# Layer 0's convolution cut into 254 and 258 blocks instead of 256 and 256, and a new order in layer 1's last projection tiles

### What is the reference?

```python
def conformer_conv(a, gate, conv_w, conv_b, ln_g, ln_b):
    u = a * jax.nn.sigmoid(gate)
    u = lax.conv_general_dilated(u, conv_w, ..., padding=[(15, 15)], feature_group_count=512) + conv_b
    return jax.nn.silu(layernorm(u, ln_g, ln_b))          # statistics over the 512 channels of a token

def even_mixer(h, ...):                                   # layer 0
    z = h @ w_in                                          # 1024 -> a, gate, p: 512 each
    ya = conformer_conv(z[..., :512], z[..., 512:1024], ...)
    yb = multiscale_pool(z[..., 1024:], pool_w, pool_scale)   # windows 2, 4, 8, 16; minus the token; 128x128 per group
    return jnp.concatenate([ya, yb], -1) @ w_out

def odd_mixer(h, ...):                                    # layer 1
    z = h @ w_in                                          # -> c, u, v: 512 each
    u, v = gelu(u), gelu(v)
    yc = fourier_mix(c, fourier_w)
    yd = u * (spatial_w @ layernorm(v) + spatial_b)       # in chunks of 128 tokens
    return jnp.concatenate([yc, yd], -1) @ w_out
```

### What was edited?

The halves become 254 and 258 blocks. The first then reads only blocks up to 255, and its convolution waits for four loads of `U` instead of eight. Of VectorE's 28 pooling steps in this stretch 16 stay ahead of the first half's statistics; the other 12 come between the evictions and normalisations of the second half's convolution. Output tiles 8 to 15 now hold two blocks of the second half, so tile 8, and no longer tile 16, waits for the second half; its load is split into two DMAs a channel group. The second half's normalisation runs three or four steps an output tile, ahead of that tile's addition, instead of two behind it. In layer 1 the last four tiles project v two at a time ahead of c.

```diff
+LN1 = ((0, 1, 2, 3), (4, 5, 6), (7, 8, 9), (10, 11, 12), (13, 14, 15), (16, 17, 18))
-VO = (0, 258)
+BLK0, BLKN, VO = (0, 254), (254, 258), (0, 258)
...
# y_load
-        dma(out=B.yTc[hf][:, c], in_=ydr[c * 128:(c + 1) * 128, :, hf * 256:hf * 256 + 256]).then_inc(*E.y_in[c].up(hf))
+        rows = ydr[c * 128:(c + 1) * 128]
+        if hf == 0:
+            dma(out=B.yTc[0][:, c, :, 0:BLKN[0]], in_=rows[:, :, 0:BLKN[0]]).then_inc(*E.y_in[c].up(0))
+        else:
+            dma(out=B.yTc[0][:, c, :, BLKN[0]:256], in_=rows[:, :, BLKN[0]:256]).then_inc(*E.y_in[c].up(1))
+            dma(out=B.yTc[1][:, c], in_=rows[:, :, 256:NB]).then_inc(*E.y_in[c].up(1))
...
# TensorE, conv
-        for tg in range(8):
+        for tg in range(4 * hf, 4 * hf + 4):
             pe.wait_ge(E.u_in[tg], "u")
         for o in range(5):
-            op = mm(ps[:, b, 0:256], lhsT=B.CW[g][:, o, :], rhs=B.U[:, g, hf * 256 + o:hf * 256 + o + 256],
+            op = mm(ps[:, b, 0:n], lhsT=B.CW[g][:, o, :], rhs=B.U[:, g, b0 + o:b0 + o + n],
...
# TensorE, out_proj
-        if l == 0 and t % 16 == 0:
+        if l == 0 and t in (0, 8):
             for c in range(4):
-                pe.wait_ge(E.y_in[c], t // 16)
+                pe.wait_ge(E.y_in[c], t // 8)
...
# TensorE, layer 1's projections (ScalarE's evictions alike); w is the tile, T_ == 8 the last four
+            elif w in (28, 29):
+                for i in range(2):
+                    vproj(2 * w - 28 + i)
+                for i in range(2):
+                    cproj(2 * w - 28 + i)
+            if T_ == 8:
+                uproj(7, j)
...
# VectorE, the loop over the 64 convolutions
-        if i < 34:
-            next(pq, None)
-        if i in (10, 20):
+        if i < 16 or 37 <= i:
             next(pq, None)
...
         if i == 34:
-            for _ in pq:
-                pass
             stat_end(0)
...
+    for _ in pq:
+        pass
     stat_end(1)
     stat_root(1)
...
# VectorE, run_out
+            if l == 0 and t < len(LN1):
+                for i in LN1[t]:
+                    ln_step(1, i)
             out_proj(l, t)
-            if l == 0 and t < 14:
-                ln_step(1, 2 * t)
-                ln_step(1, 2 * t + 1)
...
# VectorE, layer 1
     def gate(t, b):
+        dve.wait_ge(E.gelu, ("u", t // 4, 3))
         dve.wait_ge(E.sgu, t)
```

More of the change, by code:

```diff
@@ L392, in __init__ @@
         self.U = at("U", 149696, [128, NG, NB + 4], BF16)
-        self.vq = [at("vq", o, [128, 256], BF16) for o in (140288, 140800, 106688, 182720)]
+        self.vq = [at("vq", o, [128, BLKN[1]], BF16) for o in (140288, 140832, 106784, 182720)]
         self.w_out0 = at("w_out0", 107520, [128, 8, D], BF16)
         self.w_lo = at("w_lo", 62784, [128, 4, D], BF16)
-        self.stt = [[at("stt", 66560 + hf * 2048 + i * 1024, [128, 256], F32) for i in range(2)] for hf in range(2)]
-        self.t1 = [at("t1", o, [128, 2, 256], F32) for o in [100544 + i * 2048 for i in range(3)] + [70656, 72704]]
+        stt = at("stt", 66496, [128, 2 * NB], F32)
+        self.stt = [[stt[:, 2 * b0 + i * n:2 * b0 + (i + 1) * n] for i in range(2)] for b0, n in zip(BLK0, BLKN)]
+        t1 = at("t1", 70592, [128, 2, 2, BLKN[1]], F32)
+        self.t1 = [at("t1", o, [128, 2, BLKN[1]], F32) for o in (100544, 102624, 104704)] + [t1[:, 0], t1[:, 1]]
         self.yTc = [at("yTc", o, [128, 4, PH, 256], BF16) for o in (123904, 150528)]
@@ L625, in y_load @@
         sp.wait_ge(E.y_out[c], (hf, c))
-        dma(out=B.yTc[hf][:, c], in_=ydr[c * 128:(c + 1) * 128, :, hf * 256:hf * 256 + 256]).then_inc(*E.y_in[c].up(hf))
+        rows = ydr[c * 128:(c + 1) * 128]
[4 more added lines that the diff above has]
+            dma(out=B.yTc[1][:, c], in_=rows[:, :, 256:NB]).then_inc(*E.y_in[c].up(1))
     def ln_step(hf, i):
-        b0, v0 = hf * 256, VO[hf]
+        b0, v0, n = BLK0[hf], VO[hf], BLKN[hf]
         if 5 <= i < 18 and i % 4 == 1:
@@ L633, in ln_step @@
             for p in range(PH):
-                dma(out=ydr.rearrange("(g h) p b -> p h g b", h=16)[p, :, 8 * c:8 * c + 8, b0:b0 + 256],
-                    in_=B.U[p * 16:(p + 1) * 16, 8 * c:8 * c + 8, v0:v0 + 256]).then_inc(*E.y_out[c].up((hf, c)))
+                dma(out=ydr.rearrange("(g h) p b -> p h g b", h=16)[p, :, 8 * c:8 * c + 8, b0:b0 + n],
+                    in_=B.U[p * 16:(p + 1) * 16, 8 * c:8 * c + 8, v0:v0 + n]).then_inc(*E.y_out[c].up((hf, c)))
         if hf == 0 and 8 <= i < 18 and i % 4 == 0:
@@ L1208, in conv @@
         b = cv_bank()
+        n, b0 = BLKN[hf], BLK0[hf]
         pe.wait_ge(E.cw, g)
-        for tg in range(8):
+        for tg in range(4 * hf, 4 * hf + 4):
             pe.wait_ge(E.u_in[tg], "u")
         for o in range(5):
-            op = mm(ps[:, b, 0:256], lhsT=B.CW[g][:, o, :], rhs=B.U[:, g, hf * 256 + o:hf * 256 + o + 256],
+            op = mm(ps[:, b, 0:n], lhsT=B.CW[g][:, o, :], rhs=B.U[:, g, b0 + o:b0 + o + n],
                     start=o == 0, stop=o == 4)
@@ L1230, in conv_stat @@
             pe.wait_ge(E.v_v, (hf, g))
-        mm(ps[:, b, 0:256], lhsT=B.sel[:], rhs=B.U[:, g, VO[hf]:VO[hf] + 256], start=g == 0, stop=g == NG - 1)
+        n = BLKN[hf]
+        mm(ps[:, b, 0:n], lhsT=B.sel[:], rhs=B.U[:, g, VO[hf]:VO[hf] + n], start=g == 0, stop=g == NG - 1)
         pe.wait_ge(E.vq, (hf, g))
-        mm(ps[:, b + 1, 0:256], lhsT=B.sel[:], rhs=B.vq[g % 4][:], start=g == 0, stop=g == NG - 1
+        mm(ps[:, b + 1, 0:n], lhsT=B.sel[:], rhs=B.vq[g % 4][:, 0:n], start=g == 0, stop=g == NG - 1
            ).then_inc(*E.cs.up((hf, g)))
@@ L1513, in pe_program @@
                 tr(2, u)
-            if w < NT:
-                if T_ < 8:
+            if T_ < 8:
+                if w < NT:
                     cproj(w)
[L1517 to L1521, removed]
+                    uproj(T_ - 1, j)
+                    vproj(w)
+            elif w in (28, 29):
[5 more added lines that the diff above has]
+                uproj(7, j)
             if 0 <= w - 4 < NT:
@@ L1674, in conv @@
     def conv(hf, g, b):
-        v = B.U[:, g, VO[hf]:VO[hf] + 256]
+        n = BLKN[hf]
+        v, vq = B.U[:, g, VO[hf]:VO[hf] + n], B.vq[g % 4][:, 0:n]
         if (hf, g) == (0, 0):
@@ L1681, in conv @@
             act.wait_ge(E.cv, (hf, g))
-            activation(out=v, in_=ps[:, b, 0:256], func=AF.Identity, bias=B.evp[:, g, 0:1]
+            activation(out=v, in_=ps[:, b, 0:n], func=AF.Identity, bias=B.evp[:, g, 0:1]
                        ).then_inc(*E.v_a.up((hf, g)))
-            activation(out=B.vq[g % 4][:], in_=ps[:, b, 0:256], func=AF.Square, bias=B.evp[:, g, 0:1]
+            activation(out=vq, in_=ps[:, b, 0:n], func=AF.Square, bias=B.evp[:, g, 0:1]
                        ).then_inc(*E.vq.up((hf, g)))
@@ L1687, in conv @@
             act.wait_ge(E.v_v, (hf, g))
-            activation(out=B.vq[g % 4][:], in_=v, func=AF.Square).then_inc(*E.vq.up((hf, g)))
+            activation(out=vq, in_=v, func=AF.Square).then_inc(*E.vq.up((hf, g)))
     def fold(i, b):
@@ L1699, in stat_end @@
         act.wait_ge(E.cs, (hf, 31))
-        activation(out=mean[:], in_=ps[:, b, 0:256], func=AF.Copy)
-        activation(out=var[:], in_=ps[:, b, 0:256], func=AF.Square).then_inc(*E.mean.up(hf))
+        activation(out=mean[:], in_=ps[:, b, 0:BLKN[hf]], func=AF.Copy)
+        activation(out=var[:], in_=ps[:, b, 0:BLKN[hf]], func=AF.Square).then_inc(*E.mean.up(hf))
     def stat_root(hf):
@@ L1712, in ln_step @@
                 g = 2 * (i - 1) + a
-                activation(out=B.U[:, g, VO[hf]:VO[hf] + 256], in_=B.t1[(i - 1) % 5][:, a, :], func=AF.Silu,
+                activation(out=B.U[:, g, VO[hf]:VO[hf] + BLKN[hf]], in_=B.t1[(i - 1) % 5][:, a, 0:BLKN[hf]], func=AF.Silu,
                            scale=B.evp[:, g, 1:2], bias=B.evp[:, g, 2:3]).then_inc(*E.silu_y.up((hf, g)))
@@ L1906, in act_program @@
                     sq(2, u + 3)
-            if w < NT:
-                if T_ < 8:
+            if T_ < 8:
+                if w < NT:
                     c_out(w)
[L1910 to L1914, removed]
+                    u_gelu(T_ - 1, j)
+                    v_gelu(w)
+            elif w in (28, 29):
+                for i in range(2):
+                    v_gelu(2 * w - 28 + i)
+                for i in range(2):
+                    c_out(2 * w - 28 + i)
+            if T_ == 8:
+                u_gelu(7, j)
             if 0 <= w - 4 < NT:
@@ L2085, in conv_out @@
         dve.wait_ge(E.cv, (1, g))
-        tensor_scalar(out=B.U[:, g, VO[1]:VO[1] + 256], in0=ps[:, b, 0:256], scalar1=B.evp[:, g, 0:1], scalar2=None,
+        tensor_scalar(out=B.U[:, g, VO[1]:VO[1] + BLKN[1]], in0=ps[:, b, 0:BLKN[1]], scalar1=B.evp[:, g, 0:1], scalar2=None,
                       op0=ALU.add).then_inc(*E.v_v.up((1, g)))
@@ L2092, in stat_end @@
         dve.wait_ge(E.mean, hf)
-        tensor_tensor(out=var[:], in0=ps[:, b + 1, 0:256], in1=var[:], op=ALU.subtract).then_inc(*E.var.up(hf))
```

(10 more changed lines are left out.)

### Where does the old version spend its time?

The page is one execution under the profiler, slowest core; times in us unless marked ns, Lnnn a source line. Parts: engine busy times, 40 slices in busy tenths (PEclk is TensorE's granted clock), DMA queues, the critical chain, the costliest instruction groups (busy, mean ns, idle before and its releaser), DMA issues.

```text
span 2635.8 us, 33403 instructions; the slowest of 8 cores (2611.9 to 2635.8 us)
## 1 busy us (share of the span) xinstructions
PE 2409.8 (91%) x12232; PEld 1136.0 (43%) x12232; DVE 1694.1 (64%) x2765; ACT 1001.0 (38%) x1836; POOL 592.9 (22%) x826
## 2 busy tenths in 40 slices
PE   4998678798999999999999989979899999999998
PEld 2444433333434434444444438434344444444443
DVE  2479863677567657556648987357756766665664
ACT  3554720342144234224326635034324424533441
POOL 3345000521131022021028980023210001001001
PEclk9999889899999999999999999989999999999999
DMA  8997599988785777677598644978666465556345
GB/s 181 202 193 123 126 264 316 214 191 228 242 221 193 258 211 256 215 241 235 195 262 207 165 116 120 306 260 171 156 253 221 169 235 197 193 193 237 141 170 194
DMA packets 236035, 545.36 MB, mean 207 GB/s; under 512 B 26464, under 2 KB 154720, under 8 KB 228320
## 3 DMA queue, kind: packets, MB, share of 16 engines
q1 hardware_dynamic: 164624, 495.46, 57.1%
q0 software_dynamic: 71248, 47.76, 13.7%
HBM read 450.65 MB, written 140.25 MB: 224 GB/s over the span
## 4 chain that ended last, share of the span: by engine, by line
PE 68%; DVE 14%; DMA 9%; issue 2%; POOL 2%; SPq 2%; ACT 1%; DVEq 0%; ACTq 0%; POOLq 0%
PE ps L173 68%; DVE sb_G L173 5%; DVE sb_X L173 4%; SPq L183 2%; DMA xres<-sb_X 2%; DMA xres<-sb_xo 2%; DVE sb_Wt L173 1%; DMA sb_w_in<-ev_w_in 1%; DVE sb_hTs L173 1%; DVE sb_hb L173 1%; DMA sb_xin<-xres 1%; DVE sb_slot L173 1%; DMA sb_slot<-wds 1%; POOL sb_vrs L173 1%; DMA ydr<-sb_U 1%
## 5 line engine op out<-in xcount | busy, mean ns | idle before, releaser
L173 PE MATMUL ps<-sb_hTs,sb_slot 128*128 128x512 bf16 x4592 | 1030.1, 383 | 61.6 <-DVE sb_X L173 28.4
L173 DVE TENSOR_TENSOR sb_X<-sb_X,ps 128x512 f32<-128x512 f32 x752 | 508.1, 685 | 597.2 <-PE ps L173 581.3
L173 PEld LDWEIGHTS ps<-sb_hTs,sb_slot 128*128 128x128 bf16 x4592 | 445.1, 99 | 641.0 <-issue 58.2
L173 ACT ACTIVATE sb_X<-ps 128x512 f32<-128x512 f32 x616 | 367.2, 596 | 598.2 <-PE ps L173 581.9
L173 PE MATMUL ps<-sb_slot,sb_G 128*128 128x512 bf16 x2464 | 549.5, 382 | 10.7 <-DVE sb_X L173 6.7
L173 PEld LDWEIGHTS ps<-sb_slot,sb_G 128*128 128x128 bf16 x2464 | 239.8, 98 | 295.2 <-DVE sb_X L173 9.2
L173 POOL TENSOR_SCALAR sb_rs<-sb_ss 128x1 f32<-128x1 f32 x128 | 48.3, 377 | 1163.7 <-ACT sb_hb L173 982.3
L173 PE MATMUL ps<-sb_hT,sb_w_in 128*128 128x512 bf16 x1024 | 236.0, 383 | 17.1 <-DMA sb_w_in<-ev_w_in 8.4
L173 DVE TENSOR_TENSOR sb_G<-sb_X 128x512 bf16<-128x512 f32 x264 | 188.9, 715 | 9.1
L173 DVE TENSOR_TENSOR sb_G<-sb_G 128x512 bf16<-128x512 bf16 (+1 forms) x372 | 177.5, 478 | 12.6
L173 DVE SCALAR_TENSOR_TENSOR sb_hb<-sb_xin,sb_rs,sb_gain 128x1024 bf16<-128x1024 f32 x112 | 150.8, 1347 | 44.8 <-POOL sb_rs L173 44.8
(11 more groups left out here) (119 smaller groups left out, 2283.3 us busy)
## 6 DMA issues: line engine op xcount, KB each, us to landing
sb_slot<-gud SPq DMA_DIRECT2D x130, 896.0 KB, 7.3
sb_slot<-wds SPq DMA_DIRECT2D x56, 1408.0 KB, 8.2
sb_xin<-xres SPq DMA_DIRECT2D x80, 512.0 KB, 5.9
xres<-sb_xo SPq DMA_DIRECT2D x64, 512.0 KB, 8.7
sb_X<-xres SPq DMA_DIRECT2D x64, 512.0 KB, 9.9
sb_xin<-x SPq DMA_DIRECT2D x32, 512.0 KB, 6.3
sb_xo<-x SPq DMA_DIRECT2D x32, 512.0 KB, 9.7
xres<-sb_X SPq DMA_DIRECT2D x32, 512.0 KB, 11.7
```

Of the source, the lines that this page charges most:

```text
L173: op = operation(*args, **kw)
```

### What were the times without the change?

| | |
|---|---|
| median of 3 runs | 2647.06 us (2639.0 to 2696.65) |
| the profiled execution's own time | 2637.25 us |
| its span on the slowest core | 2635.8 us |
| cores, spans | 2611.9 to 2635.8 us |
| TensorE busy in matmuls | 2409.8 us, 91% |
| VectorE busy | 1694.1 us, 64% |
| ScalarE busy | 1001.0 us, 38% |
| GpSimd busy | 592.9 us, 22% |
| chain that ended last | TensorE 68%, VectorE 14%, DMA 9% |

### Did it help?

The edit cost 1.2% of the run time.

The changed kernel takes 2673.24 us (median; 2671.41 to 2775.08), the kernel before beside it 2643.68. The ratio is 1.0119, 95% interval 1.0102 to 1.0136: about 31 us slower, where 11 were forecast; 2673 lies just above the forecast range of 2634 to 2672.

The account below looks back on a forecast made before the run. VectorE, busy 19.49 of 20 us from 290 to 310, was taken to bound the changed stretch. Layer 0 loses 3 + 11 = 14 us, layer 1 gains 3, net 11 slower: 2657 us, range 2634 to 2672 (8 chances in 10).

Parts of the forecast that it names:

- The wait for U is swallowed: TensorE, layer 0: the 3.7 us wait for U goes, gain likely swallowed in the following 4.3 us wait for weights.
- The longest eviction wait, 6.6 us, goes: TensorE, layer 0: its 6.6 us eviction wait goes, as the statistics no longer stand behind the pooling starting at 266.75.
- The moved pooling delays the first half: VectorE, layer 0: 17 us of pooling moved; first half's normalisation starts 6.6 us earlier, ends about 10 later.
- Tile 0 starts 3 us later: Layer 0: output tile 0 starts some 3 us later (0 to 6), the queue of stores having hidden some before.
- Tile 8 waits about 20 us, begins near 401: 11 us lost: Layer 0: tile 8 waits some 20 us for the second half, against tile 16's 9.1 before; counted 11 us slower.
- Layer 1 gains 3 us: Layer 1's tail: waits for GpSimd's v shrink, 3 us gained of some 8, with GpSimd's own pace unchanged.
- The way to end not slower: Stores set tile 0, 5 us earlier; tile 8 waits under 10 us; layer 1 returns 8: 2636 us, no chance given.

### Why was the prediction right in direction and wrong in size?

The main cause of the 31 us: the second half of the convolution's output, which tile 16 used to need, is needed by tile 8, and it comes back 62.1 us after tile 0 (median over the cores), when tiles 0 to 7 are long done. TensorE waits 27.56 us there, where it waited 9.13 before tile 16, and from 390 to 417 hardly any compute engine works. With the halves alone put back to 256 and 256 the kernel took 1.0037 times the time before instead of 1.0119: 22 of the 31 us. These 22 are two things. With halves of 256 and 256 but tile 8 made to wait the kernel took 1.0073 times the time before, so the wait as such costs about 9.5 us and the sizes of 254 and 258, which bring the second half back later, about 12. The moved pooling is the rest: put back alone it gave 1.0080, 10 us less; with both put back 0.9999.

- **The wait for U is swallowed.** Right. It went (3.7 to nothing), the wait for the output weights behind it grew from 4.3 to 11.4, and the matmul behind that wait started at 262.19 instead of 261.82.
- **The longest eviction wait, 6.6 us, goes.** Right for that wait, the longest is now 3.7 us; but with the pooling among the second half's evictions TensorE's waits for evictions grew in all, from 11.1 to 15.9 us.
- **The moved pooling delays the first half.** The forecast had VectorE idle from 267 to 277 and the first half's normalisation start 6.6 us earlier and end 10 later. The idle time (9.83) and the start (6 earlier) came so; the end was 6 to 8 us later.
- **Tile 0 starts 3 us later.** Mis-sized: 12 us (343.5 to 355.4, medians over the cores). The sum looked at VectorE and the queue of stores alone. It missed that the DMA queue's program has the loads of the residual between the first half's stores and its loads back, and that the first of them waits for the pooling's end, now at 314.1: 10.8 us of waiting for the queue, and the first half's first load at 315.17 instead of 305.26. With the pooling put back alone that wait was gone and tile 0 started at 349.4, so the pooling makes half of the 12 us. About 3 more go with the halves (346.0 with both put back), a term that the sum did not have; the rest is open. With the residual's loads moved behind the first half's, which also takes their traffic out of this stretch, tile 0 started at 345.8. Yet the kernel's time was not told from the changed kernel's (1.0100, interval 1.0077 to 1.0123, which holds 1.0119), as tile 8 came no earlier; tile 0 alone is not what the end hangs on.
- **Tile 8 waits about 20 us, begins near 401: 11 us lost.** This is the step that failed by most: the halves cost 22 us. Tile 8 began at 417.41 after 27.56 us. The forecast put the loads 41 us and tile 8 54 us behind tile 0 (347). Nearly that was measured, 41.4 and 51.9, when tile 8 was made to wait but the halves stayed 256 and 256, with rows of 512 bytes. With 254 and 258 it was 48.0 and 62.1: the stores' rows of 508 and 516 bytes and the four loads of two blocks, for which the sum has no term, delay tile 8 by 5.9 and 4.3 us. Stores in 512-byte rows, with the two-block loads kept, gave 56.2. The other part of the miss is tile 0's.
- The Trainium skill, DMA: Bandwidth & Descriptors, section "How a descriptor splits into AXI transactions", says that a descriptor which does not start on a 256-byte boundary is read from the boundary below its start, and that the bytes fetched ahead of the start are not used but still cost transfer beats. A row of 516 bytes that starts at byte 508 of its 1024 would touch three pieces of 256 bytes and one of 512 at byte 512 two, an estimate from that section, which tells of reading and is taken here to hold for a store's rows too. The trace agrees in direction: 7.6 us to landing against 4.2 with 512-byte rows in the same program. But the start is not all of it: the first half's rows of 508 bytes, which start at byte 0, took 4.8 us where 512-byte rows took 3.6 (medians over the cores). And the other traffic counts as well: in the kernel before, among more loads and stores of the residual, the second half's 512-byte rows took 7.0. No run here shows how much is the start's and how much the length's.
- **Layer 1 gains 3 us.** Wrong in sign. From the start of the projection to the Fourier part it took 214.0 us instead of 212.4 (medians over the cores), and 214.1 with layer 1's order as the only change: some 2 us more, which the kernel's time does not tell from none (1.0010, interval 0.9995 to 1.0026). GpSimd's pace stayed, as forecast, but the step that v earlier feeds it earlier failed: v's statistics stand in VectorE's program behind a gating that TensorE now reaches later, so GpSimd waits 2.5 and 2.6 us for them where it waited 3.5 once.
- **The way to end not slower** needed the stores, not VectorE, to set tile 0, and tile 8 to wait under 10 us. The queue did set much of tile 0, but later, not earlier; the second condition was never near.

Summed by the runs, each added to the one ahead: layer 1's order 1.0010, the new normalisation schedule 0.9999, the moved pooling 1.0037, tile 8's wait 1.0073, the sizes 1.0119. The first two are not told from 1; the last three steps are about 10, 9.5 and 12 us, each uncertain by 6 to 8. With the halves and the pooling put back the wait of 9.1 us before tile 16 was gone too, yet no time was gained: VectorE's additions then waited 38 to 50 us for the residual's loads, against 3 to 13 before.

### What carries over to other kernels?

When a cut between two pieces is moved so that the first piece can start sooner, ask which consumer now straddles the cut: here two blocks of 258 made eight tiles of 3.45 us wait that had covered the second piece's way back. A transfer of two blocks may take as long to land as one of 256 (5.1 and 5.5 us in the changed kernel), and rows a few bytes off 512 were not free here: price them on the path that ends last. Before moving work to later on one engine, look for what waits for its end in another queue's program order, not only for who reads its result.

### What did the runs show of the hardware?

Loads of 4.0 KB in 4-byte pieces took 5.1 us to land in the changed kernel and 6.6 with the stores in 512-byte rows, nearly as long as the loads of 512.0 KB beside them (5.5 and 6.8). Stores of 64 KB with rows of 516 bytes took 7.6 us (median of 32), with rows of 512 bytes 4.2, with the same program otherwise; with 508-byte rows that start at byte 0 the first half's took 4.8 us, with 512-byte rows 3.6 (medians over the cores). Rows of 512 bytes took 7.0 us in the kernel before, among other traffic. After TensorE's wait of 27.56 us (granted clock 0.59 on average from 390 to 417, near the lower of its two levels, 1.2 of 2.4 GHz) the first four matmuls of tile 8 took 1.86 us and, from the fourth such group on, 1.03.
